# Attention with the values stationary and a transposed output, and the last expert's step of both layers reordered

### What does this kernel compute?

```python
def one(xs):                                   # one block of queries
    qn, qp = xs
    s = jnp.einsum('bqhd,bkhd->bhqk', qn, k_nope) + jnp.einsum('bqhd,bkd->bhqk', qp, kpe)
    p = jax.nn.softmax(s.astype(F32) * scale, axis=-1).astype(v.dtype)
    return jnp.einsum('bhqk,bkhd->bqhd', p, v)
...
return o @ w_o                                 # o is (tokens, heads * 128)
...
a = jnp.einsum('nd,edf->nef', x, w_gate)       # grouped_moe
u = jnp.einsum('nd,edf->nef', x, w_up)
act = jax.nn.silu(a) * u * gate[..., None].astype(x.dtype)
return jnp.einsum('nef,efd->nd', act, w_down).reshape(B, T, D)
```

### What does the change do?

In attention, VectorE scales the probabilities by the reciprocal of their row sum before they are transposed (`share`). The transposed probabilities of two query tiles lie side by side, and each product has a 128x128 tile of the values stationary and 256 columns of probabilities moving (`pair_v`), the prompt tile 128 (`prompt_v`); what comes out is the transposed head output, which is copied into `oT` and used by the output projection as it is, so that the output's transposes are gone. The second pair of a head is multiplied in the next head. In the experts' stage the down product of expert 14 stands inside the gate and up product of expert 15, after five of its eight steps, and its eviction ahead of expert 15's multiplication. In layer 0 expert 2's weights are loaded before the token rows are written and expert 3's after the last output product (both before only after the first gather); in layer 1 expert 3's come after expert 2's (before: ahead of the last token rows). Some buffers move for this, and the store of the caches to an earlier place in SP's order.

```diff
-        prT = A["PT"].rearrange("p (b k n) -> p b k n", b=2, k=5)
+        prT = [A["PT"].rearrange("p (k n) -> p k n", k=5), arena[:, 12800:14080].rearrange("p (k n) -> p k n", k=5)]
+        prT_prompt = arena[:, 14080:14208]
...
-        o_all = wr[:, 20480:25600].rearrange("p (t n) -> p t n", t=NT)
-        oTb = A["xn"].rearrange("p (b k n) -> p b k n", b=2, k=KT)
-        mtmp = A["cqn"][:, 512:1024]
+        oT = wr[:, 20480:25600].rearrange("p (h t) -> p h t", h=MH)
...
+                    w_load(2, 2)
...
-                    if l and t == NT - 1:
-                        sp.wait_ge(S("o_tr"), NT)
-                        w_load(3, 3)
                     sp.wait_ge(S("h2_ready"), l * NT + t + 1)
                     sp.dma_start(h2d[l][t * P:(t + 1) * P, :], h2_tile[t])\
                         .then_inc(S("h2_out" if t else "h2_first"), 16)
                     sp.dma_start(acc[l][t * P:(t + 1) * P, :], x[:, t, :]).then_inc(S("acc_in"), 16)
                 if l == 0:
                     sp.wait_ge(S("op_done"), 10 * RH)
+                    w_load(3, 3)
                 else:
                     sp.wait_ge(S("mo_done"), 10)
                     w_load(1, 1)
                     sp.dma_start(fin_row, a["norm_final"].partition_broadcast(P)).then_inc(S("misc_in"), 16)
-                sp.wait_ge(S("gath1"), l * 128 + 16)
-                w_load(2, 2)
-                if l == 0:
+                    sp.wait_ge(S("gath1"), l * 128 + 16)
+                    w_load(2, 2)
                     w_load(3, 3)
...
+                        if k == 5 and isinstance(e.n, int) and e.n == NE - 1:
+                            down(e.plus(-1))
...
-                    if not (static and e.n == 0):
+                    if not (static and e.n in (0, NE - 1)):
                         down(e.plus(-1))
...
-                pe.wait_ge(S("ex_done"), h.n * 5 + t + 1)
+                pe.wait_ge(S("p_ready"), h.n * 5 + t + 1)
                 pe.wait_ge(S("pt_a"), h.n * 5 + t)
                 for k in range(1 if t == PT else 5):
                     mm = tpose(banks(4, 2)[:, tile_cols(k)], pr[:, gp, tile_cols(k)], ident[:])
                 mm.then_inc(S("pt_done"), 1)
 
-            def prob_v(h, t):
-                gp = (h.par + t) % 2
-                pe.wait_ge(S("pt_a"), h.n * 5 + t + 1)
-                if h.n or t >= 2:
-                    pe.wait_ge(S("o_ev"), h.n * 5 + (-1, 0, 1, 3, 2)[t])
-                if t == 4 and h.n + 1 < MH:
-                    pe.wait_ge(S("hp_d"), heads_d(h.n + 1))
-                keys = [5] if t == PT else range(5)
-                for i, kt in enumerate(keys):
-                    rhs = V[:, kt, h.n * VD:h.n * VD + VD] if isinstance(h.n, int) else V[:, kt, bass.ds(h.n * VD, VD)]
-                    mm = mmul(bank[PV_BANK[t]][:, 0:VD], prT[:, gp, i, :], rhs, start=(i == 0), stop=(i == len(keys) - 1))
+            def pair_v(h, pair):
+
+                pe.wait_ge(S("pt_a"), h.n * 5 + 2 * pair + 2)
+                if h.n and not pair:
+                    pe.wait_ge(S("o_ev"), 3 * h.n - 1)
+                for kt in range(5):
+                    mm = mmul(bank[6 + pair][:, 0:256], V[:, kt, h.n * VD:h.n * VD + VD], prT[pair][:, kt, :],
+                              start=(kt == 0), stop=(kt == 4))
                 mm.then_inc(S("pv_done"), 1)
+
+            def prompt_v(h):
+
+                pe.wait_ge(S("pt_a"), h.n * 5 + 5)
+                pe.wait_ge(S("o_ev"), 3 * h.n + 1)
+                mmul(bank[6][:, 0:P], V[:, 5, h.n * VD:h.n * VD + VD], prT_prompt, start=True, stop=True).then_inc(S("pv_done"), 1)
 
             def main(h):
                 nope(h, 0, True)
                 rope(h, 0, False)
                 rope(h, 1, True)
                 nope(h, 1, False)
+                if h.n:
+                    pair_v(fixed(h.n - 1, 2), 1)
                 prob_T(h, 0)
                 nope(h, 2, True)
                 rope(h, 2, False)
                 prob_T(h, 1)
-                prob_v(h, 0)
                 nope(h, 3, True)
                 rope(h, 3, False)
                 rope(h, 4, True)
                 nope(h, 4, False)
+                pair_v(h, 0)
                 prob_T(h, 2)
-                prob_v(h, 1)
                 if h.n + 1 < MH:
                     head_proj(h.n + 1, 0)
                 prob_T(h, 3)
-                prob_v(h, 2)
 
             def tail(h):
                 prob_T(h, 4)
-                prob_v(h, 3)
-                prob_v(h, 4)
+                prompt_v(h)
+
+            def out_rows(t):
+
+                if t == 0:
+                    pe.wait_ge(S("mw_o"), 16)
+                pe.wait_ge(S("o_ev"), 3 * MH - 2 if t < 2 else 3 * MH)
+                for hf in range(2):
+                    if t:
+                        pe.wait_ge(S("mo_evac"), 2 * t + hf - 1)
+                    for k in range(KT):
+                        mm = mmul(bank[4 + hf][:], oT[:, k, tile_cols(t)], w_o[:, k, hf * 512:hf * 512 + 512],
+                                  start=(k == 0), stop=(k == KT - 1))
+                    mm.then_inc(S("mo_done"), 1)
 
             head_proj(0, 0)
             for h in range(MH):
@@ -1624,32 +1643,12 @@
                 if h:
                     tail(fixed(h - 1, 2))
                 main(fixed(h, 2))
-
-            def o_T(t):
-                pe.wait_ge(S("o_ev"), 5 * MH - NT + t + 1)
+            tail(fixed(MH - 1, 2))
+            pe.wait_ge(S("pt_a"), 5 * MH)
+            for t in range(NT):
+                out_rows(t)
                 if t == 0:
-                    pe.wait_ge(S("ex_done"), 5 * MH - 1)
-                if t:
-                    pe.wait_ge(S("oTa"), t)
-                    pe.wait_ge(S("oTd"), t)
-                for k in range(KT):
-                    mm = tpose(banks(2, 2)[:, tile_cols(k)], o_all[:, t, tile_cols(k)], ident[:])
-                mm.then_inc(S("o_tr"), 1)
-            o_T(0)
-            tail(fixed(MH - 1, 2))
-            pe.wait_ge(S("mw_o"), 16)
-            for t in range(NT):
-                if t + 1 < NT:
-                    o_T(t + 1)
-                pe.wait_ge(S("oTa"), t + 1)
-                pe.wait_ge(S("oTd"), t + 1)
-                for hf in range(2):
-                    if t:
-                        pe.wait_ge(S("mo_evac"), 2 * t + hf - 1)
-                    for k in range(KT):
-                        mm = mmul(bank[4 + hf][:], oTb[:, t % 2, k, :], w_o[:, k, hf * 512:hf * 512 + 512],
-                                  start=(k == 0), stop=(k == KT - 1))
-                    mm.then_inc(S("mo_done"), 1)
+                    pair_v(fixed(MH - 1, 2), 1)
                 if t:
                     h2_T(1, t - 1)
...
-                g, gp = h.n * 5 + t, (h.par + t) % 2
-                act.wait_ge(S("pt_done"), g + 1)
-                if not (isinstance(g, int) and g < 2):
-                    act.wait_ge(S("pv_done"), g - 1)
-                w = P if t == PT else 640
-                A_(prT[:, gp].rearrange("p k n -> p (k n)")[:, 0:w], banks(4, 2)[:, 0:w], ACT.Copy).then_inc(S("pt_a"), 1)
+                act.wait_ge(S("pt_done"), h.n * 5 + t + 1)
+                if h.n:
+                    act.wait_ge(S("pv_done"), 3 * h.n - 2 if t < 2 else 3 * h.n if t < PT else 3 * h.n - 1)
+                if t == PT:
+                    dst, src = prT_prompt, bank[4][:, 0:P]
+                else:
+                    dst = prT[t // 2][:, :, P * (t % 2):P * (t % 2) + P]
+                    src = banks(4, 2)[:, 0:640].rearrange("p (k n) -> p k n", k=5)
+                A_(dst, src, ACT.Copy).then_inc(S("pt_a"), 1)
 
             def main(h):
                 expo(h, 0)
@@ -1965,8 +1967,8 @@
                 expo(h, 2)
                 probT_evac(h, 1)
                 expo(h, 3)
+                expo(h, 4)
                 probT_evac(h, 2)
-                expo(h, 4)
                 probT_evac(h, 3)
 
...
+                    if static and e.n == NE - 1:
+                        y_evac(e.plus(-1))
                     act_mul(e)
                     if not (static and e.n == NE - 1):
                         x_evac(e.plus(1))
-                    if not (static and e.n == 0):
+                    if not (static and e.n in (0, NE - 1)):
                         y_evac(e.plus(-1))
...
-            def recip(h, t):
+            def share(h, t):
+
+                gp = (h.par + t) % 2
                 dve.wait_ge(S("ex_done"), h.n * 5 + t + 1)
                 ch.link(v.reciprocal(sm_inv[:, t:t + 1], sm_sum[:, t:t + 1]))
-
-            def o_evac(h, t):
-                dve.wait_ge(S("pv_done"), h.n * 5 + t + 1)
-                dst = o_all[:, t, h.n * VD:h.n * VD + VD] if isinstance(h.n, int) else o_all[:, t, bass.ds(h.n * VD, VD)]
-                v.tensor_scalar(dst, bank[PV_BANK[t]][:, 0:VD], sm_inv[:, t:t + 1], None, ALU.mult).then_inc(S("o_ev"), 1)
+                w = P if t == PT else 640
```

(85 more changed lines are left out.)

### What does the profiler show before the change?

One profiled execution on the slowest core, in us unless ns is written; L12 is line 12 of the kernel. 1 busy time (PEld: TensorE's weight loads), 2 busy tenths in 40 slices (PEclk: granted clock), 3 DMA queues, 4 the chain that ended last, 5 costly groups with the idle time before them and its releaser, 6 DMA issues.

```text
span 1727.8 us, 17357 instructions
## 1 busy us (share of the span) xinstructions
PE 1661.3 (96%) x6332; PEld 935.2 (54%) x6332; DVE 714.6 (41%) x1188; ACT 262.3 (15%) x558; POOL 183.0 (11%) x280
## 2 busy tenths in 40 slices
PE   4999999999999999999999999899999999999996
PEld 2864475644746447564356444455566665554442
DVE  1425543256333653335665333232444444533324
ACT  5000000000000000000021111042233331111111
POOL 2000100011000110001101222111000000022222
PEclk9999999999999999999999999999999999999998
DMA  8632461014610155101496999770011014589994
GB/s 316 222 144 99 148 238 69 29 41 151 236 71 0 49 182 219 49 0 51 167 316 208 336 336 334 260 223 1 8 21 25 8 51 145 178 294 336 332 310 146
DMA packets 172546, 274.23 MB, mean 159 GB/s; under 512 B 26299, under 2 KB 121295, under 8 KB 167368
## 3 DMA queue, kind: packets, MB, share of 16 engines
q1 hardware_dynamic: 158088, 236.26, 39.4%
q0 software_dynamic: 8960, 26.71, 5.6%
q10 hardware_dynamic: 5440, 10.49, 1.7%
HBM read 245.91 MB, written 33.37 MB: 162 GB/s over the span
## 4 chain that ended last, share of the span: by engine, by line
PE 87%; DMA 4%; SPq 4%; DVE 3%; issue 1%; ACT 1%; POOL 0%; POOLq 0%; DVEq 0%; ACTq 0%
PE banks L1115 11%; PE banks L1191 11%; PE banks L1384 10%; PE banks L1090 8%; PE banks L1401 5%; PE banks L1516 4%; PE banks L1650 4%; PE banks L1187 3%; PE banks L1259 3%; PE banks L1269 2%; PE banks L1247 2%; PE banks L1592 2%; PE banks L1470 2%; DMA wr<-in_moe_w_down 2%; PE banks L973 2%; PE banks L1558 2%
## 5 line engine op out<-in xcount | busy, mean ns | idle before, releaser
L1384 PE MATMUL banks<-wr,arena 128*128 128x512 f32 x512 | 225.6, 593 | 4.9 <-DMA wr<-in_moe_w_down 4.2
L1191 PE MATMUL banks<-wr 128*128 128x512 f32 x432 | 191.4, 592 | 0.0
L1115 PE MATMUL banks<-wr 128*128 128x256 f32 x768 | 170.9, 381 | 0.0
L1115 PEld LDWEIGHTS banks<-wr 128*128 128x128 f32 x768 | 146.4, 192 | 23.1 <-issue 3.6
L1384 PEld LDWEIGHTS banks<-wr,arena 128*128 128x128 f32 x512 | 94.8, 190 | 113.6 <-issue 113.5
L1090 PE MATMUL banks<-wr,arena 128*128 128x512 f32 x320 | 141.2, 596 | 1.3 <-ACT arena L1757 1.3
L1191 PEld LDWEIGHTS banks<-wr 128*128 128x128 f32 x432 | 80.0, 190 | 91.2 <-issue 91.2
L1401 PE MATMUL banks<-wr,arena 128*128 128x512 f32 x256 | 115.4, 593 | 0.9 <-ACT arena L1873 0.9
L1090 PEld LDWEIGHTS banks<-wr,arena 128*128 128x128 f32 x320 | 59.8, 191 | 70.9 <-issue 70.6
L906 POOL DMA_INDIRECT acc_dram<-arena,put_ids x30 | 58.4, 1946 | 263.3 <-DVE arena L2435 263.3
L2420 DVE SCALAR_TENSOR_TENSOR arena<-banks,slot_w,arena 128x256 f32<-128x256 f32 x32 | 15.5, 484 | 170.9 <-ACT arena L1869 170.9
(11 more groups left out here) (324 smaller groups left out, 2150.7 us busy)
## 6 DMA issues: line engine op xcount, KB each, us to landing
wr<-in_w_ada SPq DMA_DIRECT2D x24, 2048.0 KB, 7.5
wr<-in_moe_w_gate SPq DMA_DIRECT2D x32, 1024.0 KB, 8.7
wr<-in_moe_w_up SPq DMA_DIRECT2D x32, 1024.0 KB, 13.3
wr<-in_moe_w_down SPq DMA_DIRECT2D x32, 1024.0 KB, 15.3
wr<-in_ret_w_in SPq DMA_DIRECT2D x12, 2048.0 KB, 14.3
wr<-in_ret_w_in SPq DMA_DIRECT2D x8, 1024.0 KB, 11.2
wr<-in_ret_w_out SPq DMA_DIRECT2D x4, 2048.0 KB, 7.8
arena<-mod_rows_dram SPq DMA_DIRECT2D x14, 512.0 KB, 6.9
```

What stands on the lines that cost most here:

```text
L1115: mm = mmul(dst[:, r * 256:r * 256 + 256], lhs, rhs, start=(start and r == 0 and k == 0), stop=(k == 3), skip_group_check=True)
L1191: mm = mmul(dst, X[X_OF[p]][:, k, cols], W[p][:, k, :], start=(k == 0 and p not in ("P2", "P7", "P3")), stop=(k == 3), skip_group_check=True)
L1384: mm = mmul(bank[2][:], xgT[:, e.par, k, :], expert_w(e.buf)[0][:, k].rearrange("p g f -> p (g f)"), start=(k == 0), stop=(k == KT - 1))
```

### What were the times without the change?

| | |
|---|---|
| median of 3 runs | 1729.52 us (1728.82 to 1730.99) |
| profiled execution, own time | 1729.84 us |
| its span | 1727.8 us |
| mean granted TensorE clock | 0.992 |
| PE busy | 1661.3 us (96%) |
| DVE / ACT / POOL busy | 714.6 / 262.3 / 183.0 us (41 / 15 / 11%) |
| DMA traffic over the span | 274.23 MB, mean 159 GB/s |
| chain that ended last | PE 87%, DMA 4%, SPq 4%, DVE 3% |

### What was expected?

The prediction took TensorE, busy 96% of the span, to bound the kernel. Its sum was 1729.5 + 1.3 (attention) - 5.2 (experts, two layers) + 0 (weight loads) = 1725.6 us, between 1720 and 1731.

### Did it help?

| | before | after |
|---|---|---|
| median of 20 runs each | 1729.65 us (1724.72 to 1731.98) | 1732.91 us (1730.21 to 1737.74) |
| profiled execution, own time | 1729.84 us | 1730.76 us |
| span of that execution | 1727.8 us | 1729.0 us |
| PE busy | 1661.3 us | 1655.8 us |
| DVE busy | 714.6 us | 726.7 us |

What follows compares the result with a forecast made beforehand.

Steps and rivals of the forecast that it cites:

- the experts' part: Both experts' ends, expert 14's product put ahead of six instructions of expert 15's gate and up: -5.2 us for two layers.
- attention at +1.3 us: All attention terms together: 6.5 us saved and 7.8 us added, so +1.3 us.
- The products with the values: Attention: bigger tiles save TensorE nothing, as a 256-column instruction should take 0.22 us, twice one of 128, with half as many.
- The output's transposes: Attention: five transposes of the output go, eight instructions each, about 0.9 us each, so 4.5 us saved.
- The eight short waits for ScalarE before probability transposes: Attention: short waits before probability transposes go, about 2 us saved.
- The seams between heads: Between heads: TensorE waits some 0.9 us for the prompt's copy, scores 0.35 us sooner; +0.75 us a head, 5.3 in seven.
- The last head: The last seam in attention: 0.5 us added.
- Head 0: Normalising before the transpose costs about 2 us in head 0; from head 1 on the previous head's second pair hides it.
- the strongest counter-argument of the prediction: Scaling queued on VectorE delays every head's transposes another 1 us; with half the experts' tail gain, 1736 us; slower: 0.12.
- The weight loads: Experts' weight loads move within DMA time that was idle: 0 us.
- The last expert's step: Both experts' ends: expert 14's product starts 2.6 us sooner; expert 15's, 1.6 us later, stays behind the read back.

### Why was the prediction wrong?

The forecast was 1725.6 us, 0.2% faster, between 1720 and 1731; the kernel took 1732.9 us, 0.24% slower. The main cause is the attention part. Alone it made the kernel 0.39% slower (1735.3 against 1729.0 us), while the experts' part alone made it 0.16% faster (1727.0 us). Inside attention the largest loss is at the seams between heads, where TensorE had 1.1 us of a product less to do while ScalarE copied keys and probabilities. With the first pair's product put into each seam and the prompt's product put where it alone had gained nothing (1734.1 us), the kernel took 1726.2 us instead of 1732.9.

These steps of the forecast failed. It gave the experts' part 2.6 us in layer 0, where it gained nothing. It put attention at +1.3 us, where the stretches from the first head to the experts of layer 1 grew by 4.1 us: the waits of the last head and the seams were sized too small, and the late load of the gate rows was not in the sum. And it put the later weight loads of layer 1 at nothing.

- **The products with the values.** Said: no gain from 256 moving columns, since ten instructions of 128 columns take 1.12 us and those of 256 should take twice as long each. Measured: 2.16 us for two tiles against 2.24, so nearly as said, though 16 such products come to 1.3 us. The output's transposes (40 instructions, 4.4 us) went as said. The eight short waits for ScalarE before probability transposes, put at 2 us, went too and were worth 3.1 us from start to start (0.39 us each).
- **The seams between heads.** Said: a wait of 0.9 us, the scores 0.35 us sooner, so 0.75 us a head, 5.3 us in seven. The wait was right: 0.90 us from start to start. The scores came only 0.29 us sooner in three of the seven seams and 0.11 us in the other four, as the forecast had read the old time from one of the three (1.63 us; in the four it was 1.45), and as the product behind the wait took 0.33 instead of 0.22 us. In the forecast's own reckoning that is 6.5 us. Refilling the seams shortened the heads by 7.1 us, 1.02 us a seam. Together with the short waits and the wider products, a head grew by only 0.34 us (24.98 against 24.64 us), less than the 0.5 us that these terms of the forecast give together (0.75 less 0.25). The copy of the prompt's probabilities was not the only limit either: with the prompt's product taken out of the seam alone the kernel took 1734.1 us, no faster, because the scores then waited for ScalarE's copy of the keys.
- **The last head.** Said: 0.5 us. Measured: waits of 1.35, 0.89 and 0.41 us for ScalarE's copies, where one of 0.42 us had been; from start to start 2.7 us more. The product of the previous tile and the output's first transposes had stood between them, and both were gone at once. The forecast counted the transposes as pure gain (4.5 us), though two of the five had covered copies here.
- **Head 0.** Said: about 2 us for the scaling, none in the other heads. Measured: 1.8 us, once. Right, and with it the strongest counter-argument of the prediction, that the scaling would hold up every head, falls: the scaled probabilities were waited for in no other head, not even with the seams full.
- **What else the moved product gates.** Not in the forecast at all. SyncE loads the gate rows of layer 1 once the last product with the values is done. That product moved behind the first output tile, so the rows were issued at 1434.7 instead of 1417.0. VectorE waited 12.5 us for them and TensorE 1.65 us for VectorE. With these rows loaded one product earlier the kernel took 1730.7 us (ratio to before 1.0006 instead of 1.0024), and the output and routing stretch shrank from 100.2 to 98.3 us, below the 98.7 of before.
- **The weight loads.** Said: 0. In layer 0 no difference is seen. In layer 1, attention alone made the experts 1.9 us longer (213.4 against 211.5). Expert 3's weights now come after the output products instead of before the last rows. Between 1520 and 1600 the DMA moved 339 GB/s instead of 311, and TensorE's listed waits for expert weights in layer 1 were 2.5 instead of 1.8 us. Expert 0's weights come later too (issued at 1441.2 instead of 1425.5), behind the same rows. That the late loads are the cause is read from the traces, and not shown: neither was tried by itself, as expert 3's buffer holds the attention output until then. Nor is the size firm: with the experts' new order the late loads made this stage 0.4 us longer (210.3 against 209.9), and the same code gave 210.0 to 211.2 us in five profiles.
- **The last expert's step.** Said: 2.6 us in each layer. In layer 1 it gained 1.6 us without the new attention and 3.1 us with it (213.4 to 210.3): right in size, within what single profiles can tell. In layer 0 it gained nothing (289.8 us in both kernels). VectorE did evict expert 14's rows earlier, but a scatter is issued only once the one before it has landed, and expert 13's took 9.4 us there: GpSimd waited 8.2 us and issued expert 14's at 1109.0, its rows having been ready since 1105.9. Counted from the first expert's start that is 0.6 us sooner than before, though the rows were ready 2.9 us sooner. The trace of the kernel before held this limit already: expert 13's scatter was issued at 1100.9 and took 9.4 us, up to 1110.3, and expert 14's eviction ended at 1110.5. In layer 1 no such wait was there, and expert 14's scatter followed its eviction. The Trainium skill, page "DMA: Bandwidth & Descriptors", section "Two DMAs through the same engine are not ordered", says that what orders two such transfers is the wait on the first one's semaphore before the second is issued; the trace shows this wait as the 8.2 us, and the forecast left it out of the chain. A second thing hides in the equal times. TensorE began the next layer's first projection 1.7 us sooner than before, and lost that in it, since its lower clock came there (16 instructions in 8.73 instead of 7.03 us), while before it had come just ahead (8 instructions in 5.40 instead of 3.70 us). Each of the two profiles holds it once there.
- **The clock.** Not in the forecast. TensorE's granted clock fell from 2.4 to 1.2 GHz for a while behind the new waits in some executions: after head 0's wait of 1.76 us it was 0.57 of full speed over 4 us in one profile, in which the heads were 1.6 us longer, and stayed at 1.00 behind the same wait in the profile of after. The Trainium skill, page "TensorE: Matmul & The Clock Gate", section "The HAM clock gate (the "warmup" mystery)", says that the hardware sets this clock by how busy the array has been, over a window that runs free of the kernel; the traces agree in that the same wait is followed by the lower clock in one execution and not in another. The profile of after, at a mean clock of 0.994, is 2 us faster than the median of its 20 runs, among which those at 0.991 took 1735.1 and 1737.7 us. The clock goes with the scatter between runs of one kernel. It is not shown to have made the kernel slower: its mean clock over 20 runs is 0.993, and that of the kernel before over 25 runs 0.992.

The sum by the traces: +2.6 us in the heads, +1.5 us in the output stage, 1.9 us of loss and 3.1 us of gain in layer 1's experts, 0 in layer 0: +2.9 us, against the measured ratio's 0.24% (4.1 us, interval 2.9 to 5.2) and a difference of the medians of 3.3 us. The 4.1 us of attention can be told apart as an estimate, each term from start to start: seams +6.5, last head +2.7, head 0 +1.9, the late rows +1.8, against 4.4 for the output's transposes, 3.1 for the short waits and 1.3 for the wider products.

### What carries over to other kernels?

When a change moves a product, ask first what it stood in front of: what copies it covered, and which semaphore counts of other engines and DMA queues are released by it. Here the loss of one product of 1.1 us cost nearly its own length at every seam, and the later end of another held back a load that is no part of attention; with the products put in better places, the same change was 0.31% faster than the kernel before instead of 0.24% slower. A step that ends sooner only helps if what follows is waiting for it and for nothing else, so follow the chain one link further, to the transfer before.

### What did the runs show of the hardware?

- Short waits cost TensorE more here than their listed length: seven waits listed as 0.74 us, 5.2 us together, were worth 7.1 us.
- A wait of 1.76 us, with two of 1.1 us in the 20 us before it, was followed by a stretch at 1.2 GHz (mean granted clock 0.57 over 4 us) in one execution and by none in another. At the output product 32 instructions took 15.60 us instead of 13.90 behind waits of 1.36, 0.88 and 0.42 us. Such a stretch cost 1.6 to 1.7 us in these profiles, and whether it comes varies from run to run.
- Matmul instructions of 128 fp32 columns were issued every 0.112 us and those of 256 every 0.216 us: for equal work the wider ones took 4% less.
- A scatter with addition of 128 rows took 9.4 us to land beside the loads of 4.3 MB of weights (364 GB/s in all between 1098 and 1109 us), and the next one 6.2 us beside less traffic (109 GB/s between 1110 and 1115 us).
